# When the weight loads and the stores of an MLP's hidden stage, and the loads of the gate behind it, change their order on the SyncE queue

**Trace summary.** One profiled execution on the slowest core, in us unless ns is written; L12 is line 12 of the kernel. 1 busy time (PEld: TensorE's weight loads), 2 busy tenths in 40 slices (PEclk: granted clock), 3 DMA queues, 4 the chain that ended last, 5 costly groups with the idle time before them and its releaser, 6 DMA issues.

```text
span 2767.4 us, 45427 instructions
## 1 busy us (share of the span) xinstructions
PE 2647.8 (96%) x16628; PEld 2357.0 (85%) x16628; DVE 1879.6 (68%) x2672; ACT 1144.7 (41%) x2330; POOL 803.0 (29%) x736
## 2 busy tenths in 40 slices
PE   7989999899998999999999998999989999999998
PEld 4978877789997899999788887888879999888886
DVE  4677777655565876656898986223696666788886
ACT  3355555445553432222454444223342232354452
POOL 1122012056661222221144443000132222134444
PEclk9999999999999999999999999999999999999999
DMA  6244343422243334344534467124534333634446
GB/s 238 84 148 162 127 141 130 130 84 70 68 157 122 122 116 139 135 142 154 195 128 152 130 187 204 31 72 131 170 101 147 134 134 134 223 120 154 135 141 129
DMA packets 238061, 375.11 MB, mean 136 GB/s; under 512 B 18932, under 2 KB 182932, under 8 KB 234584
## 3 DMA queue, kind: packets, MB, share of 16 engines
q1 hardware_dynamic: 234408, 360.23, 39.2%
q0 software_dynamic: 3504, 12.91, 2.3%
HBM read 276.60 MB, written 96.48 MB: 135 GB/s over the span
## 4 chain that ended last, share of the span: by engine, by line
PE 54%; issue 7%; DVE 4%; DMA 2%; POOL 1%; ACT 1%; POOLq 0%; SPq 0%; DVEq 0%; ACTq 0%
PE psum L110 18%; PE psum L112 18%; PE psum L111 18%; DMA scratch_x_mid<-half_acc 1%; PE psum L3591 1%; DVE half_h_lo L3044 1%; DVE half_acc L3231 0%; POOL half_small L2891 0%; DMA half_m<-scratch_mixT 0%; PE psum L3602 0%; ACT half_tmp L2704 0%; DVE half_h_raw L3063 0%; DMA gate_x<-scratch_x_mid 0%; PE psum L3562 0%; DVE half_w0r_raw L3176 0%
## 5 line engine op out<-in xcount | busy, mean ns | idle before, releaser
L2927 POOL TENSOR_TENSOR half_acc<-half_acc,half_tmp 128x512 f32<-128x512 f32 x174 | 291.7, 1691 | 355.7 <-ACT half_tmp L2704 268.3
L2704 ACT ACTIVATE half_tmp<-psum 128x512 f32<-128x512 f32 x174 | 104.0, 598 | 300.9 <-PE psum L112 300.7
L3231 DVE TENSOR_TENSOR half_acc<-half_acc,psum 128x512 f32<-128x512 f32 x240 | 160.5, 679 | 73.3 <-PE psum L112 54.5
L2597 ACT ACTIVATE half_snap_u<-psum 128x288 f32<-128x288 f32 x128 | 52.6, 411 | 284.1 <-PE psum L112 284.1
L110 PE MATMUL psum<-half_h_hi,half_w0q_hi 128*128 128x288 f32 x512 | 152.8, 299 | 7.7 <-DVE half_h_lo L3044 6.6
L110 PE MATMUL psum<-half_h_hi,half_w1q_hi 128*128 128x288 f32 x512 | 151.7, 296 | 1.6 <-DVE half_w1q_lo L3070 1.6
L111 PE MATMUL psum<-half_h_lo,half_w0q_hi 128*128 128x288 f32 x512 | 151.6, 296 | 0.0
L112 PE MATMUL psum<-half_h_hi,half_w0q_lo 128*128 128x288 f32 x512 | 151.1, 295 | 0.0
L111 PE MATMUL psum<-half_h_lo,half_w1q_hi 128*128 128x288 f32 x512 | 151.0, 295 | 0.0
L112 PE MATMUL psum<-half_h_hi,half_w1q_lo 128*128 128x288 f32 x512 | 150.5, 294 | 0.0
L3089 DVE TENSOR_TENSOR half_piece<-psum,half_snap_u 128x576 f32<-128x576 f32 (+1 forms) x68 | 49.0, 721 | 105.5 <-PE psum L112 79.0
(11 more groups left out here) (742 smaller groups left out, 8954.9 us busy)
## 6 DMA issues: line engine op xcount, KB each, us to landing
scratch_hid<-half_piece SPq DMA_DIRECT2D x64, 576.0 KB, 4.1
patt_mod_w<-in_ada_w_ffn SPq DMA_DIRECT2D x32, 768.0 KB
half_w0q_raw<-in_w SPq DMA_DIRECT2D x24, 1024.0 KB, 5.0
half_w1q_raw<-in_w SPq DMA_DIRECT2D x24, 1024.0 KB, 5.0
scratch_hid_sums<-half_sum SPq DMA_DIRECT2D x96, 256.0 KB, 2.8
patt_mod_w<-in_ada_w_att SPq DMA_DIRECT2D x16, 1024.0 KB, 5.2
half_s0q_raw<-scratch_hid SPq DMA_DIRECT2D x22, 512.0 KB
half_s1q_raw<-scratch_hid SPq DMA_DIRECT2D x22, 512.0 KB, 4.0
```

The source lines that it names most:

```text
L2597: act.activation(out[:, grp, :], psum[:, bank(product, grp), 0:GN], ACT.Copy).then_inc(a.c.snap, 1)
L2704: act.activation(out, psum[:, o_bank_of(product, j), :], ACT.Copy).then_inc(a.c.taken, 1)
L2927: pool.tensor_tensor(part, part, snapshot(a, n, m), ALU.add).then_inc(a.c.added, 1 if i % SLABS else 3)
L3231: dve.tensor_tensor(part, part, of, ALU.add).then_inc(a.c.read, 1)
```

**Timings so far.**

| | us |
|---|---|
| median of 3 runs | 2762.05 (2761.93 to 2769.33) |
| the profiled execution, its own time | 2769.33 |
| its span, first to last instruction | 2767.4 |
| TensorE busy | 2647.8 |
| VectorE busy | 1879.6 |
| ScalarE busy | 1144.7 |
| GpSimd busy | 803.0 |

**Task.**

```python
for i in range(DEPTH):
    h_p = modulated_norm(x_p, norm1_g[i], sh1_p, sc1_p)
    if i % N_MIXERS == 0: m_p = mla_prompt_mixer(...)
    else:                 m_p, _ = chunk_mlp_mixer(h_p, idx_p, p)
    x_p = x_p + gt1_p[:, None, :] * m_p
    f_p = sq_relu_ffn(modulated_norm(x_p, norm2_g[i], sh2_p, sc2_p), ffn_w1[i], ffn_w2[i])
    x_p = x_p + gt2_p[:, None, :] * f_p

def chunk_mlp_mixer(h, idx, p):
    z = jax.nn.gelu(h @ p['w_in'])
    u, v = jnp.split(z, 2, axis=-1)
    v = rmsnorm(v, p['g_v'])
    ...
    return g @ p['w_o'], v

def sq_relu_ffn(h, w1, w2):
    return jnp.square(jax.nn.relu(h @ w1)) @ w2
```

**Modification.** The diff makes two groups of edits. In `hidden_steps` on SP the store of pair 0 goes ahead of the loop, and each turn of the loop loads w1 of pair i + 1 and then stores pair i, where before it stored the pair before i; the separate store of pair 14 behind the loop goes away. In the gate's front, the loads of w_in share four semaphores instead of eight, and load n waits for split n - 4; loads 12 to 15 and the load of token tile 2 move behind the small tables; ScalarE's, GpSimd's and VectorE's instructions at the edges of the last slab change places; and TensorE's first pass covers five weight tiles instead of three and then two.

```diff
@@ -2157,7 +2157,7 @@
         self.power = small[:, 12:13]
         self.bs = small[:, 13:].rearrange("p (a g) -> p a g", a=2)
 
-        self.raw_in, self.x_in = ph.sems("gate_raw_in", KT), ph.sems("gate_x_in", 3)
+        self.raw_in, self.x_in = ph.sems("gate_raw_in", 4), ph.sems("gate_x_in", 3)
 
         def sem(name):
             return ph.sem(f"gate_{name}")
@@ -2392,16 +2392,16 @@
                     sp.sem_inc(a.c.piece_stored[1][f], 16)
 
             def hidden_steps(a):
+                store_pair(a, Pair(a, 0))
                 with sp.Fori(0, FFS // 2 - 1) as m:
-                    for before, i in ((Pair(a, 0, m), Pair(a, 1, m)), (Pair(a, 1, m), Pair(a, 2, m))):
+                    for i in (Pair(a, 1, m), Pair(a, 2, m)):
                         sp.wait_ge(a.c.hid_ready, i.count(UNITS))
                         load_w1(a, i, 1)
-                        store_pair(a, before)
+                        store_pair(a, i)
                 i = Pair(a, FFS - 1)
                 sp.wait_ge(a.c.hid_ready, i.count(UNITS))
                 slab = SLABS * a.layer
                 load_w2(a, slab, 0)
-                store_pair(a, Pair(a, FFS - 2))
                 sp.wait_ge(a.c.hid_ready, unit_done(i, P5, 0))
                 load_w2(a, slab, 1)
                 for n, product in enumerate((P6, P2, P7)):
@@ -2437,10 +2437,10 @@
 
             def load_w(n):
                 half, k = n // KT, n % KT
-                if n >= KT:
-                    sp.wait_ge(g.w_ready, n - KT + 1)
+                if n >= 4:
+                    sp.wait_ge(g.w_ready, n - 3)
                 sp.dma_start(g.raw[half][k][:], io["cm_w_in"][k, :, (1 - half) * D:(2 - half) * D]
-                             ).then_inc(g.raw_in[k], 16)
+                             ).then_inc(g.raw_in[n % 4], 16)
 
             def load_gate_x(t):
                 if t >= 3:
@@ -2472,13 +2472,12 @@
             sp.wait_ge(a.c.f_ready, pair_end(last + 3))
             load_w(5)
             sp.wait_ge(a.c.f_ready, SLABS * N_JOBS)
-            for n in range(6, 2 * KT):
+            for n in range(6, 12):
                 load_w(n)
             sp.wait_ge(a.c.added, 3 * STEPS)
             load_table(sp, g.scale_t, io["mod"], 1, SCALE1, 0, g.tab_in)
             load_table(sp, g.shift_t, io["mod"], 1, SHIFT1, 0, g.tab_in)
             wait_stored(a)
-            load_gate_x(2)
             sp.dma_start(g.ws[:, 0], io["w_sT"]).then_inc(g.ws_in, 16)
             sp.dma_start(g.bs[:, 0, :], io["b_sT"]).then_inc(g.const_in, 16)
             for b in range(NB):
@@ -2488,6 +2487,11 @@
             for b in range(NB):
                 rows = slice(b * TS, (b + 1) * TS)
                 sp.dma_start(g.ws[rows, 1, :, rows], io["w_sT"][0:TS, :, 0:TS]).then_inc(g.blocks_in, 16)
+            load_w(12)
+            load_w(13)
+            load_gate_x(2)
+            load_w(14)
+            load_w(15)
             a = second
             for t in range(2, TT):
                 if t + 1 < TT:
@@ -2771,8 +2775,8 @@
                 act.activation(junk[:], g.x[t % 3][:], ACT.Square, accum_out=g.ss[:, t % 2:t % 2 + 1]).then_inc(g.ss_ready, 1)
 
             def split_w(n):
+                act.wait_ge(g.raw_in[n % 4], 16 * (n // 4 + 1))
                 half, k = n // KT, n % KT
-                act.wait_ge(g.raw_in[k], 16 * (half + 1))
                 act.activation(g.w_hi[half][k][:], g.raw[half][k][:], ACT.Copy).then_inc(g.w_hi_ready, 1)
 
             def gate_hT(t):
@@ -2822,15 +2826,16 @@
                                    ).then_inc(g.gT_ready, 1)
 
             def edge(j, place):
-                at = ((1, 2), (2, 1), (2, 2), (3, 1), (3, 2))
-                if (j, place) in at:
-                    split_w(at.index((j, place)))
-                if (j, place) in ((2, 2), (3, 0)):
-                    gate_squares(j - 2)
+                if (j, place) in ((1, 2), (2, 1), (2, 2)):
+                    split_w(((1, 2), (2, 1), (2, 2)).index((j, place)))
+                if j == 3 and place < 2:
+                    gate_squares(place)
 
             project_steps(first, 2)
             output_steps(first, edge)
 
+            split_w(3)
+            split_w(4)
             gate_hT(0)
             split_w(5)
             gate_hT(1)
@@ -2947,14 +2952,14 @@
                 for n in steps_of(a):
                     i, j = n // PAIRS, n % PAIRS
                     last = i % SLABS == LAST
-                    if last:
-                        extra(j, 0)
                     if i % SLABS:
                         add(a, n, 1)
                         add(a, n, 0)
                     if last:
+                        extra(j, 0)
+                    add(a, n, 2)
+                    if last:
                         extra(j, 1)
-                    add(a, n, 2)
                     if last:
                         store_tile(a, 2 * j)
                         store_tile(a, 2 * j + 1)
@@ -3372,20 +3377,18 @@
             def edge(j, place):
                 if j == 2 and place < 2:
                     split_w(place)
-                if j == 3 and place == 0:
+                if j == 3 and place < 2:
+                    gate_norm(place)
+                if j == 3 and place == 1:
                     split_w(2)
-                    gate_norm(0)
-                    gate_norm(1)
-                if j == 3 and place == 1:
+                if j == 3 and place == 2:
+                    gate_hT(0)
                     split_w(3)
-                    gate_hT(0)
                     gate_hT(1)
-                if j == 3 and place == 2:
-                    split_w(4)
 
             project_steps(first, 2)
             output_steps(first, edge)
-            for n in range(5, 2 * KT):
+            for n in range(4, 2 * KT):
                 split_w(n)
             norm_v(0)
             norm_v(1)
@@ -3607,8 +3610,9 @@
             project_steps(first, 2)
             output_steps(first, gate_T)
 
+            EARLY = 5
             pe.wait_ge(first.c.read, read_done(LAST * PAIRS + 3, C21))
-            for k0, k1 in ((0, 3), (3, 5), (5, KT)):
+            for k0, k1 in ((0, EARLY), (EARLY, KT)):
                 for n in range(2):
                     for t in range(2):
                         pe.wait_ge(g.hT_ready, 2 * t + 2)
```

**Outcome.** The edit cost 5.7% of the run time.

The change costs 159.6 us. The kernel after has a median of 2922.28 us (2920.67 to 2926.9, 4 runs), the kernel before in the same session 2762.73 us (2761.93 to 2769.33, 4 runs); the ratio is 1.0574, 95% interval 1.0554 to 1.0595. The prediction was 2930 with a range of 2865 to 2990. The profiled execution of after took 2918.59 us, its span is 2916.7 against 2767.4; the traces account for that difference of 149.3 us.

The account below looks back on a forecast made before the run. It took TensorE, busy 96% of the span, as the bound, so only its waits and clock count. Hidden-step delay 118, clock 30, last steps 9 and gate 9 sum to 166 us; forecast 2930 us, range 2865 to 2990.

Parts of the forecast that it names:

- Issue, +9.3: Hidden step: SP issues the next w1 load behind the stores, 9.3 us after the step opens; 11.5 kept for the bound.
- Rival 2: Hidden steps: VectorE and GpSimd still meet, 28 x (6.8 + 1.1) + 18 = 239 us, 3001 us; chance 0.08.
- GpSimd's start, +14.9: Hidden step: the load lands 5.6 us after issue, at +14.9, then GpSimd's sums start; each step costs 4.2 us more.
- The clock, 30 us: Hidden steps: TensorE's low clock after waits costs two steps in three, 28 x 1.1 = 30 us; bounds 0 and 45.
- Rival 1: Hidden steps: every step also pays the clock, 28 x (4.2 + 1.6) + 18 = 178 us, 2940 us; chance 0.13.
- The loops together: Hidden loops of both layers: 118 us of delay plus 30 us of low clock.
- The last step, 9 us: Last hidden step and hand-over to slabs: late `load_w2` costs 4.6 us per layer, 9 in all; bounds 6 and 14.
- The gate, +9: Gate's front: loads 12 to 15 behind the tables delay the third tile's transposes by 9 us; bounds +14 and -9.
- What TensorE gains it waits for at `gate_hT`.: Gate's front: removing the 1.94 us wait and swapping edges gains nothing, as `gate_hT` stands behind two scales and `read_8`.
- The sum: Whole kernel: 166 us on the profiled 2769.33 gives 2935; 2928 against the median, stated as 2930.
- rival 3: Light case: landing 4.9 us after issue, no clock loss, gate -9; 95 us, 2857 us; chance 0.11.
- Rivals 4 and 5: Hidden-stage load stays hidden, landing free up to +10.7: gate +9, 2771 us, or -9, 2753 us; chance 0.03 each.

Follow-up runs that it names:

- e5: e1 with unneeded matmuls on TensorE ahead of its two waits (8 ahead of P4, 14 ahead of P3); 2902.09 us, ratio 1.0492 to the kernel before.
- e2: Kernel before with only the gate's edits, all of them; 2775.2 us, ratio 1.0033.
- e10: Kernel before with only SP's weight loads 12 to 15 and load of token tile 2 moved behind the tables; 2779.0 us, ratio 1.0047.
- e7: e2 with loads 12 to 15 and that of token tile 2 ahead of the tables again; 2771.42 us, ratio 1.0022 to the kernel before.
- e3: Kernel before with SP's load of w1 behind the two piece stores and ahead of the stores of sums; 2785.38 us, ratio 1.0074.
- e4: Kernel before with SP's load of w1 behind the piece stores and a wait for all five sums, ahead of their stores; 2812.18 us, ratio 1.017.
- e6: Kernel before with ScalarE's queue issuing the loads of w1 at the start of each step, SP only storing; 2765.77 us, ratio 1.0.
- e1: Kernel before with only SP's order of loads and stores in `hidden_steps` changed; 2913.17 us, ratio 1.0528.
- e11: e10 with the ring of four semaphores instead of eight, and ScalarE's wait to match; 2778.69 us, ratio 1.0058 to the kernel before.

**Why the prediction was right, and where it was off.**

The mechanism of the hidden stage was right: the load queued behind `store_pair`, two waits a step, steps of 26 to 28.5 us. Its terms, in order:

- **Issue, +9.3.** Measured +9.71 (9.52 to 10.00), 0.4 later. It stood on taking VectorE's sums without GpSimd beside them, and they are: the fourth sum takes 0.69 us instead of 1.78, and GpSimd's own take 1.26 to 1.29. Rival 2 needed the two to meet, and they never do. Those rows agree with the rule of the Trainium skill that the prediction names (SBUF — State Buffer, "Who interferes with whom").
- **GpSimd's start, +14.9.** Measured +15.05: from issue to start it is 5.34 us and not 5.6, which takes back most of the later issue, and that is luck. From that start to the next step the prediction had 11.7, and it measured 11.85. The step delay without the clock is 4.5 us instead of 4.2, 126 us instead of 118.
- **The clock, 30 us.** This term was mis-sized: about 10, by e5 (11 us) and by the trace (26 x 0.38). That two steps in three meet the low clock was right (18 of 28). That each of them loses 1.6 us in P3 was not; only 8 did, because the low stretch lay over P4 in the other 10, and I had noted that this is free without counting how often. The rule that I set beside it (the Trainium skill, TensorE: Matmul & The Clock Gate, "HAM oscillation — how this bites in real kernels") made all 28 steps pay 1.6 us, 45 us in all. The granted clock does fall in 18 of 28 turns of the loop, so the trace agrees with that rule in most turns and not in every one, and in e5, with the idle time filled, the stretch stands at 1.00; what it costs here is a quarter of what 28 full payments would be. Rival 1 falls with it (its sum, 28 x 5.8 + 18, is 180 and not 178).
- **The loops together.** 148 predicted, 138.3 measured: 126 and 10, and 2 more in the first steps (28.02 and 25.86 us, where 21.24 stood).
- **The last step, 9 us.** Layer 0: `load_w2` is issued at 1379.02, the copy of P7 holds P4 for 3.92 us, and P5's second product starts at +32.57 (1402.03), where before had +28.1 (1328.34); the prediction's +28.0 and +32.6 are these, though it calls the product the first. From the last opening read to `load_w(3)` it is 4.5 us more (359.07 against 354.58). Layer 1's end is 3.5 us longer. 8 for 9.
- **The gate, +9.** Right by the medians (e2: +9), and 7.9 in the trace of after, but two steps inside it cancel. The tables start 7.4 us earlier, not 5: 2.0 of that from the missing loads (e10), the rest from the other edits. So tile 15 was ready at +69.0 behind `load_w(3)` (1797.57), where I had it at +72.2. And from there to the transposes it is 8.15 us, where I counted 6. This stretch stands at a low clock:

```profile
1797.57:1805.72 8.15, 8.15 (x30) 6.54 (x29) 4.82 (x5) 0.60 (x1) 1.52 (x2) 0.76 0.00 0
```

  By it 0.24 x 8.15 = 2.0 us (an estimate) are the clock's. The prediction said that the low clock "is paid in either"; but before pays it behind the transposes (0.83 over 1724.06 to 1734.06), after ahead of them. The +9 is luck in part. My upper bound, +14 if the store lands no earlier, is near what e10 measures, +13.2, though its tables start 2.0 us earlier.
- **"What TensorE gains it waits for at `gate_hT`."** So it does. The wait of 1.94 is gone, and the wait ahead of the gate's first product is 4.75 us in after, where it is 1.22 in kernels with the old order (before, at 1686.35, and e10). The v half begins 1.85 us later, not at the same time. In after this is hidden, since TensorE waits for the late weights behind it (1.64, 1.95 and 1.65 us); e7, which keeps this edit and drops the late loads, has 2.4 over the kernel before. So the nothing that I gave the edit holds only because of the late loads.
- **The sum.** The prediction was 2935 for the profiled execution's own time; 2918.59 came. The spans differ by 149.3, 17 less than 166: 10 in the loops, 1 in the last steps, 1 in the gate by the stretch above, and 3 in its later part (from the third transposes to layer 1's first read, 340.6 us before and 337.2 after), of which some 1.7 (0.17 x 10, an estimate) are the low clock that before has there behind the transposes; the first stretch was 1.5 shorter. The medians differ by 159.6, since the profiled execution of before took 6.6 us more than its median and that of after 3.7 less; so against the median of before I was 8 us too high, and the change costs 10 us more than the two profiled executions say. Where those 10 us lie no trace shows.

The light case (rival 3) failed in its landing of 4.9 and a gate of -9, but its "no clock" was nearer than my 30; my range's lower end of 2865 left out the 2857 of that case, although I called it the end of the range. Rivals 4 and 5 named the right threshold, 10.7 against a measured 10.55; e3 shows that they would even have been wrong for a load at +4.5, because the load lands later in the middle of the stores than behind them.

**What to carry to other kernels.**

In an in-order DMA queue a load costs nothing until its landing passes the latest time that its consumers' chain allows, and one for one beyond it, in every turn of the loop. Work that time out first (here 22.4 - 11.85 = +10.55), then add up the issue, which includes each wait that stands ahead of it, and the flight among what is in flight then. If a queue must wait for results before it stores them, put the next load ahead of the wait or on another engine's queue. And where two waits follow one another, a slow clock between them is free, so count only the part behind the last (after: 8 of 18 low stretches cost time).

**What the runs showed of the hardware.**

- From the issue of the same 1 MB load to GpSimd's start it is 5.1 us with nothing ahead and two stores of 576 KB issued 2.0 us behind it (before), 5.3 right behind the stores (after), 5.7 right ahead of the sums' stores (e4) and 6.6 with two stores of 576 KB begun 2.4 us ahead and the sums' stores 1.9 us behind (e3).
- VectorE's sum of 128x512 takes 1.78 us beside GpSimd and 0.69 alone; GpSimd's of the same size takes 1.62 (e6, 1128.00) and 1.29.
- With two waits a step (1.58 and 2.21 us in the step shown) the granted clock fell in 18 of 28 steps, over P3 in 8 and over P4 in 10. Steps of the same code differ by 2.2 us for that and for the flight (26.3 to 28.5). With one wait a step, some 1.4 us long (e4), it fell in none of the 26.
- 22 matmuls a step whose results nobody uses made e1 11 us faster (e5).
- The last tile's store, a DMA that adds into its destination, took 8.2 us until SP or GpSimd, which wait for it, went on (all the gate's edits, and e7), 10.2 (e11), 12.4 (e10) and 13.5 (before), for the same bytes.
